# A two-block transformer on one core: the wait of all engines behind attention dropped in two layers, with other orders at the stage starts

### Which function is being tuned?

```python
for l in range(2):                                   # x is 512 x 1024
    x = x + 0.5 * swiglu(rmsnorm(x, ffn1_norm[l]), ffn1_wg[l], ffn1_wu[l], ffn1_wd[l])
    h = rmsnorm(x, mix_norm[l]) @ w_in[l]            # "mixer inputs"
    o = concat(mla(h_a), nsa(h_b), diff(h_c))        # attention of three kinds, width 1024
    x = x + o @ w_out[l]                             # output projection
    x = x + 0.5 * swiglu(rmsnorm(x, ffn2_norm[l]), ffn2_wg[l], ffn2_wu[l], ffn2_wd[l])
x = rmsnorm(x, final_norm)
proj = rms_norm(x, norm1_w) @ w_in_2                 # "second inputs": 20 feature chunks, 6 of tokens
q, k = rms_norm by head(aq), rms_norm by head(ak)    # "head norms", on the first 8 chunks
x = x + concat(dilated_attention(q, k, av), hgrn2(...)) @ w_out_2
x = x + expert_choice_moe(rms_norm(x, norm2_w), ...) # 16 experts
```

### Which lines change?

- `meet` between attention and the output projection is gone in both layers. TensorE has its own function for that projection (`mixed`): it reads the chunks of the attention output in the order in which they are made, waits for each one, does the first two products up to the last chunk before it waits for that, and starts in bank 6. It still waits first for the low parts of the first two pieces.
- In the mixer and second inputs the high part of the third piece is made before the parts of x, not after its squares.
- `first_pair` puts the matmul with ones behind the low terms of both products, not of the first.
- In the second inputs the head norms come three features later, the two token buffers are swapped, and the high part of the first token piece is made at feature 17, not after all features.

```diff
@@ -340,7 +340,7 @@
     HEAD_RMS, FINAL_RMS = [view(4096, T), view(4608, T)], view(5120, T)
     HEAD_SQ = [view(16384 + T * n, T) for n in range(4)] + [sq[:, 0], sq[:, 1]]
     RCOL, G12 = small[:, 96:100], small[:, 104:112]
-    TOKENS_HI = [rounded("token_cols0", "prob", 0, 4 * T), rounded("token_cols1", "mix", 16384, 4 * T)]
+    TOKENS_HI = [rounded("token_cols0", "mix", 16384, 4 * T), rounded("token_cols1", "prob", 0, 4 * T)]
     LB, OMLB, LBT = small[:, 32:40], small[:, 40:48], small[:, 48:56]
     XIN = view(0, 8192, a=KC)
     HTOK = view(8192, 4096, a=NT)
@@ -623,7 +623,7 @@
     per_layer = 2 * FFN_ITEMS + MIX_ITEMS
     base_second = LAYERS * per_layer
     base_moe = base_second + SECOND_ITEMS
-    STAGES_BEFORE_ROUTER = 2 * LAYERS + 5
+    STAGES_BEFORE_ROUTER = LAYERS + 5
     STAGES_BEFORE_MOE = STAGES_BEFORE_ROUTER + 3
 
 
@@ -822,11 +822,7 @@
                     pool.wait_ge(piece_high, c.next(piece_high))
                     pool.tensor_tensor(q["lo"], q["raw"], q["hi"].bitcast(F32), ALU.subtract).then_inc(piece_split, 1)
 
-            low(0, 1)
-            meet(pool, c, "pool")
-            low(2, 3)
-            for n in range(4, KC):
-                low(n)
+            low(*range(KC))
             up_low(base, 0)
             up_low(base, 1)
             down_low(base, 0)
@@ -972,7 +968,6 @@
 
             high(0)
             high(1)
-            meet(act, c, "act")
             for n in range(KC + 1):
                 if n + 2 < KC:
                     high(n + 2)
@@ -1133,12 +1128,11 @@
                 act.activation(TURNED_VALUES[t], bank[6 + t % 2].rearrange("p (i n) -> p i n", i=NT), ACT.Copy).then_inc(values_act, 1)
 
             queries, keys = mla_groups(l)
-            high(0, 1)
+            high(0, 1, 2)
             for k in range(KC):
                 x_part(k, COL_MIX + 8 * l, h_hi, down_used)
             for k in range(KC):
                 x_square(k)
-            high(2)
             x_root()
             latents = queries["src"] + keys["src"]
             for n, (v, squares) in enumerate(latents):
@@ -1187,6 +1181,8 @@
                 if q["first"]:
                     arrived(q["item"])
                 if n == FEATURES:
+                    act.wait_ge(head_sums, 8)
+                elif n == FEATURES + 1:
                     act.wait_ge(prod_ready, done + FEATURES)
                 elif n > FEATURES + 1:
                     act.wait_ge(prod_ready, done + pieces_[n - 1][0])
@@ -1205,33 +1201,34 @@
             act.wait_ge(up_ready, c.next(up_ready, 0))
             high(0)
             high(1)
+            high(2)
             act.wait_ge(gains_ready, 1)
             for k in range(KC):
                 act.wait_ge(down_used, c.next(down_used))
                 act.activation(h_hi[:, k], x[:, k], ACT.Copy, scale=G12[:, k:k + 1]).then_inc(x_high, 1)
             for k in range(KC):
                 square(k)
-            high(2)
             x_root()
             act.wait_ge(mean_ready, c.next(mean_ready))
             act.activation(FINAL_RMS, FINAL_RMS, ACT.Sqrt).then_inc(root_ready, 1)
             for n in range(FEATURES):
                 if n + 3 < FEATURES:
                     high(n + 3)
-                if n < 8:
-                    act.wait_ge(taken_dve, evicted + n + 1)
-                    act.wait_ge(head_sums, max(n - 5, 0))
-                    act.activation(HEAD_SQ[n % 6], SECOND_FEATURES[n], ACT.Square).then_inc(head_squared, 1)
-                if 5 <= n < 13:
-                    act.wait_ge(head_mean, n - 4)
-                    act.activation(HEAD_RMS[(n - 5) % 2], HEAD_RMS[(n - 5) % 2], ACT.Sqrt).then_inc(head_root, 1)
-                if n == 13:
+                if 3 <= n < 11:
+                    act.wait_ge(taken_dve, evicted + n - 2)
+                    act.wait_ge(head_sums, max(n - 8, 0))
+                    act.activation(HEAD_SQ[(n - 3) % 6], SECOND_FEATURES[n - 3], ACT.Square).then_inc(head_squared, 1)
+                if 8 <= n < 16:
+                    act.wait_ge(head_mean, n - 7)
+                    act.activation(HEAD_RMS[n % 2], HEAD_RMS[n % 2], ACT.Sqrt).then_inc(head_root, 1)
+                if n == 16:
                     act.wait_ge(for_act, c.next(for_act))
                     act.activation(LBT, LBT, ACT.Exp).then_inc(for_dve, 1)
+                if n == 17:
+                    high(FEATURES)
                 if n > 16:
                     act.wait_ge(taken_dve, evicted + n)
                     act.activation(SECOND_FEATURES[n - 1], SECOND_FEATURES[n - 1], ACT.Silu)
-            high(FEATURES)
             high(FEATURES + 1)
             act.wait_ge(taken_dve, evicted + FEATURES)
             act.activation(SECOND_FEATURES[-1], SECOND_FEATURES[-1], ACT.Silu)
@@ -1389,7 +1386,7 @@
                         pe.wait_ge(x_low, c.next(x_low))
                     last = mm(o, w_hi(k), lo[:, k], start=False, stop=k == KC - 1)
                 last.then_inc(ready[n], 1)
-                if n == 0 and sums:
+                if n == len(outs) - 1 and sums:
                     x_sums()
 
         def norm(groups, into=bank[7]):
@@ -1551,6 +1548,34 @@
             for n in range(6, 9):
                 c.skip(w_in[(b + n) % SLOTS], 16)
 
+        def mixed(b):
+            jobs, order = mixed_out(b), (6, 7, 3, 4, 5, 0, 1, 2)
+            freed, taken = c.at.get(o_done.name, 0) - KC, c.at.get(taken_dve.name, 0)
+
+            def terms(n, at):
+                for a in at:
+                    if n == 0:
+                        pe.wait_ge(o_done, freed + a + 1)
+                    for part, (w, r) in enumerate(jobs[n]["terms"][3 * order[a]:3 * order[a] + 3]):
+                        last = mm(bank[4 + (n + 2) % 4], w, r, start=a + part == 0, stop=a + part == KC + 1)
+                if at[-1] == KC - 1:
+                    last.then_inc(prod_ready, 1)
+
+            pe.wait_ge(piece_split, c.next(piece_split, 2))
+            c.skip(w_in[b % SLOTS], 16)
+            terms(0, range(KC - 1))
+            terms(1, range(KC - 1))
+            terms(0, [KC - 1])
+            terms(1, [KC - 1])
+            for n in range(2, KC):
+                pe.wait_ge(piece_split, c.next(piece_split))
+                if jobs[n]["piece"]["first"]:
+                    c.skip(w_in[jobs[n]["piece"]["item"] % SLOTS], 16)
+                if n > 3:
+                    pe.wait_ge(taken_dve, taken + n - 3)
+                terms(n, range(KC))
+            c.skip(taken_dve, KC)
+
         def second_inputs(b):
             jobs = second_jobs(b)
             act0, dve0 = c.at.get(taken_act.name, 0), c.at.get(taken_dve.name, 0)
@@ -1578,12 +1603,12 @@
                     x_sums()
                     pe.wait_ge(x2_summed, KC - 1)
                     mm(bank[6], ones, SQ_SUM2, start=True, stop=True).then_inc(sums2_ready, 1)
-                if 5 <= n < 13:
-                    pe.wait_ge(head_squared, n - 4)
-                    pe.wait_ge(head_mean, max(n - 6, 0))
-                    if n < 7:
+                if 8 <= n < 16:
+                    pe.wait_ge(head_squared, n - 7)
+                    pe.wait_ge(head_mean, max(n - 9, 0))
+                    if n < 10:
                         pe.wait_ge(root_ready, c.next(root_ready, 0) + 1 + LAYERS * 3)
-                    mm(bank[6 + n % 2], cst(C_BLK, P), HEAD_SQ[(n - 5) % 6], start=True, stop=True).then_inc(head_sums, 1)
+                    mm(bank[6 + n % 2], cst(C_BLK, P), HEAD_SQ[(n - 8) % 6], start=True, stop=True).then_inc(head_sums, 1)
                 if n == FEATURES - 1:
                     pe.wait_ge(head_mean, 8)
                     for i in range(NT):
@@ -1708,8 +1733,7 @@
             meet(pe, c, "pe")
             attention(mixer_pairs(), turned_keys(b + MIX_ITEMS))
             pe.drain().then_inc(attended, 1)
-            meet(pe, c, "pe")
-            gemm(mixed_out(b + OUT_ITEM), split=False, into=4)
+            mixed(b + OUT_ITEM)
             ffn(b + MIX_ITEMS, *FFN_X[1])
         second_inputs(base_second)
         meet(pe, c, "pe")
@@ -1934,16 +1958,16 @@
             for n, X in enumerate(SECOND_FEATURES):
                 dve.wait_ge(prod_ready, done + n + 1)
                 V.tensor_tensor(X, bank[n % 6], rms, ALU.mult).then_inc(taken_dve, 1)
-                if 6 <= n < 14:
-                    head_scale(n - 6)
-                if 5 <= n < 13:
-                    dve.wait_ge(head_sums, n - 4)
-                    V.tensor_scalar(HEAD_RMS[(n - 5) % 2], bank[6 + n % 2], 1.0 / 64, EPS, ALU.mult, ALU.add).then_inc(head_mean, 1)
-                if n == 13:
+                if 9 <= n < 17:
+                    head_scale(n - 9)
+                if 8 <= n < 16:
+                    dve.wait_ge(head_sums, n - 7)
+                    V.tensor_scalar(HEAD_RMS[n % 2], bank[6 + n % 2], 1.0 / 64, EPS, ALU.mult, ALU.add).then_inc(head_mean, 1)
+                if n == 15:
```

(7 more changed lines are left out.)

### Where does the old version spend its time?

One profiled execution on the slowest core, in us unless ns is written; L12 is line 12 of the kernel. 1 busy time (PEld: TensorE's weight loads), 2 busy tenths in 40 slices (PEclk: granted clock), 3 DMA queues, 4 the chain that ended last, 5 costly groups with the idle time before them and its releaser, 6 DMA issues. The chain is left out here.

```text
span 3403.1 us, 43319 instructions
## 1 busy us (share of the span) xinstructions
PE 3096.0 (91%) x16564; PEld 2345.2 (69%) x16564; DVE 1763.8 (52%) x2693; ACT 920.1 (27%) x1627; POOL 1161.6 (34%) x687
## 2 busy tenths in 40 slices
PE   8999999989999999999998999989866765998998
PEld 6888666668888788876666788867856754644444
DVE  7666635746666766663565666656157823011111
ACT  4222323532221322232343222232263322111110
POOL 4444254444443444434444444423334431000000
PEclk9999999999999999999889999989985686999999
DMA  4222120023222222213001322212200011699997
GB/s 187 100 104 92 56 112 19 2 75 112 93 92 98 88 93 97 106 56 112 19 1 56 112 94 100 103 54 93 93 38 1 1 38 56 255 423 421 426 425 333
DMA packets 40028, 411.32 MB, mean 121 GB/s; under 512 B 4432, under 2 KB 4688, under 8 KB 6992
## 3 DMA queue, kind: packets, MB, share of 16 engines
q1 hardware_dynamic: 39744, 408.02, 30.6%
q0 software_dynamic: 144, 1.38, 0.1%
HBM read 407.28 MB, written 2.10 MB: 120 GB/s over the span
## 5 line engine op out<-in xcount | busy, mean ns | idle before, releaser
L803 POOL TENSOR_TENSOR ffn_parts<-ring,ffn_parts 128x2048 fp32r<-128x2048 f32 x88 | 407.3, 4629 | 771.4 <-ACT ffn_parts L913 771.4
L2090 DVE SCALAR_TENSOR_TENSOR x<-banks,x 128x512 f32<-128x512 f32 x704 | 475.3, 691 | 329.1 <-PE banks L1623 328.7
L1802 PE MATMUL banks<-experts,tokens 128*64 128x256 f32 x2048 | 276.5, 386 | 49.5 <-DMA experts<-moe_w 47.2
L1802 PEld LDWEIGHTS banks<-experts,tokens 128*64 128x64 f32 x2048 | 151.5, 137 | 169.1 <-DMA experts<-moe_w 67.8
L1612 PE MATMUL banks<-x_parts_high,ffn_parts 128*128 128x512 f32 x672 | 264.3, 393 | 0.0
L1611 PE MATMUL banks<-x_parts_high,ffn_parts 128*128 128x512 f32 x672 | 264.1, 393 | 0.0
L1610 PE MATMUL banks<-h_lo,ffn_parts 128*128 128x512 f32 x672 | 261.7, 389 | 2.6 <-POOL ffn_parts L803 2.6
L1610 PE MATMUL banks<-x_parts_low,ffn_parts 128*128 128x512 f32 x672 | 263.5, 392 | 0.0
L1611 PE MATMUL banks<-h_hi,ffn_parts 128*128 128x512 f32 x672 | 261.4, 389 | 0.0
L1612 PE MATMUL banks<-h_hi,ffn_parts 128*128 128x512 f32 x672 | 261.4, 389 | 0.0
L913 ACT ACTIVATE ffn_parts<-ring 128x2048 fp32r<-128x2048 f32 x88 | 168.6, 1916 | 287.7 <-PE banks L1612 287.7
(11 more groups left out here) (371 smaller groups left out, 6743.7 us busy)
## 6 DMA issues: line engine op xcount, KB each, us to landing
experts<-moe_w SPq DMA_DIRECT2D x128, 1536.0 KB, 12.4
ring<-ffn_w SPq DMA_DIRECT2D x88, 1536.0 KB, 6.3
ring<-mix_w SPq DMA_DIRECT2D x24, 1536.0 KB, 6.3
ring<-second_w SPq DMA_DIRECT2D x16, 1536.0 KB, 6.3
x<-x_in SPq DMA_DIRECT2D x8, 256.0 KB, 7.7
out<-x SPq DMA_DIRECT2D x8, 256.0 KB, 2.4
table<-const_in POOLq DMA_DIRECT2D x1, 1344.0 KB, 9.7
const<-const_in SPq DMA_DIRECT2D x1, 480.0 KB, 12.4
```

The source lines that it names most:

```text
L803: pool.tensor_tensor(s[:, 1], w, s[:, 0].bitcast(F32), ALU.subtract).then_inc(up_split, 1)
L1802: last = mm(o, xs[:, k, half], w[:, k], start=k == 0, stop=k == KC - 1, skip_group_check=True)
L2090: V.scalar_tensor_tensor(x[:, q], bank[4 + q % 4], scale, x[:, q], ALU.mult, ALU.add).then_inc(down_used, c.one(down_used))
```

### How fast was the old version?

| | before |
|---|---|
| measured time, median of 3 | 3403.53 us (3401.18 to 3409.32) |
| profiled execution, its own time | 3404.84 us |
| its span | 3403.1 us |
| TensorE (PE) busy | 3096.0 us, 91% |
| VectorE (DVE) busy | 1763.8 us, 52% |
| GpSimd (POOL) busy | 1161.6 us, 34% |
| ScalarE (ACT) busy | 920.1 us, 27% |
| mean granted TensorE clock | 0.944 |

### Did it help?

Change in run time: -0.31%.

The changed kernel takes 3397.60 us (median of 19 executions, 3387.35 to 3403.23) where the kernel before, run beside it, takes 3407.71 us (3401.18 to 3413.84). The ratio is 0.9969, with a 95% interval of 0.9962 to 0.9976: some 10 us less, where 17 were forecast, and 3397.6 lies outside the range of 3381 to 3393.

What follows compares the result with a forecast made beforehand. The prediction took TensorE to bound every stage touched, so only its own waits count: 14.8 (second inputs) + 0.8 (barrier) + 1.5 (mixer inputs) = 17 us less, 3386.5 us, range 3381 to 3393.

Steps and rivals of the forecast that it cites:

- The second inputs gain 14.8 us: Second inputs: the waits of 5.47 and 5.67 us and some 1.6 us of slow clock go, together about 14.8 us.
- The barrier behind attention is worth 0.4 us in each layer, and the new order of chunks nothing: Between attention and output projection: barrier worth 0.8 us in all; new chunk order hides nothing, the last chunk being made before.
- The mixer inputs gain 0.5 to 1 us each: Mixer inputs: 2.18 us wait filled, 3.17 us wait hangs on the root; 0.5 to 1 us per layer, 1.5 in all.
- The head norms are on no path: Second inputs: the head norms were on no path, so no time was put for their move three features later.
- In the FFNs the later sum costs nothing, as 1/rms is needed only 11 us later: FFNs: the later matmul with ones was claimed to cost nothing, as 1/rms is needed only 11 us later.
- the later sums as a danger: Slower case: late head norms hold up second inputs, with later FFN sums cost 20 us, for 3407 us; slower given 0.02.

### Why was the prediction right in its gains and wrong in its sum?

The main cause of the measured 10 us is the second inputs (the projection behind the second layer, `second_inputs`). Two waits of TensorE are gone there, 5.47 us for the third piece of the weights and 5.67 us for the first token piece, the first with a matmul with ones that comes that much earlier, the second with the slow clock behind it. The stretch from the last down product of the FFN ahead to the fourth piece fell from 39.18 to 32.53 us, the one from there to the second attention from 182.43 to 173.75 us. Done alone in the kernel before, the third piece's high part made ahead of x gave 3399.24 us and the swapped token buffers 3400.53 us, beside 3406.61 us: 7.4 and 6.1 us.

What took part of it back is the later matmul with ones in `first_pair`, the sum of squares from which 1/rms is made. Moved alone it made the kernel before slower, 3412.31 beside 3406.97 us, ratio 1.0018 (1.0007 to 1.0030).

- *The second inputs gain 14.8 us.* Right. The forecast put the fourth piece 7.5 us earlier and the tokens 7.3; with each part alone those stretches fell by 7.6 and 7.5 us. In the changed kernel the first fell by 6.65, at a granted clock of 0.87 in it where the third piece alone had 0.93.
- *The barrier behind attention is worth 0.4 us in each layer, and the new order of chunks nothing.* Right by the trace: the gap behind attention went from 7.84 to 7.46 us. The kernel before with only this part changed took 3406.39 beside 3406.97 us, ratio 1.0002 (0.9993 to 1.0012), which can't tell 0.8 us from nothing. TensorE still waits for GpSimd's low parts of the first two pieces, made from high parts that ScalarE starts after the last chunk of attention; with that chunk ready first there is nothing to read ahead of it.
- *The mixer inputs gain 0.5 to 1 us each.* Right for the part that made it: with the third piece early alone the stretch fell by 1.0 us in both layers (30.54 and 30.51 to 29.53). The wait ahead of the fourth piece hangs on the root and takes up what is filled ahead of it. In the changed kernel, where the matmul with ones is later too, the stretch took 30.74 us in layer 1 and 27.91 in layer 2, at granted clocks of 0.89 and 1.00; with that matmul late in these inputs and early in the FFNs it took 29.5 us in both, so its place costs nothing here.
- *The head norms are on no path.* Right: with the matmuls with ones put back and the norms at their old features the changed kernel took 3379.65 us, with the norms at the new ones 3379.47 us.
- *In the FFNs the later sum costs nothing, as 1/rms is needed only 11 us later.* This is the step that failed. The 11 us are the second up product, which TensorE has to do ahead of the first down product, and the chain from the sum to that down product was taken to be shorter. Behind the first output projection it is 14.3 us long (764.14 to 778.47), and the down product already waited 0.38 us for its end in the kernel before. A sum 1.8 us later is then a down product 1.8 us later: the wait became 2.2 us behind both output projections and 1.14 us in the first FFN, where there was none. In the FFN that opens the second layer the up product waits for GpSimd instead: what the filled wait ahead of the sum gave (2.40 to 0.58 us) turned into a longer wait for GpSimd (1.76 to 3.54 us), with a slower clock behind it. Moved alone, the sum made the four FFNs 5.0 us longer; the measured time rose by 5.3 us, with an interval of 2.4 to 10 us. The forecast did name the later sums as a danger, together with the head norms, at 20 us, but put nothing for them in its sum.

What made the chain long is one row that the forecast passed over: VectorE's subtraction for the first hidden chunk took 4.95 us, where the operations of the same size just ahead of it took 0.68 and 0.69, because it started 0.2 us behind a subtraction of 4.59 us on GpSimd and ended 0.56 us after it. With GpSimd's start held back behind it in the changed kernel, it took 0.69 us, and the first down product came 11.95 us behind the matmul with ones without a wait; the 4.6 us then fell on a later product of VectorE (3.70 us instead of 1.51), and the kernel was no faster, 3401.45 beside 3397.60 us. The Trainium skill, "SBUF — State Buffer", section "SBUF: two separate sides", says that VectorE and GpSimd share a port pair which the one that starts first holds for its whole instruction, also against a VectorE operation with both inputs in SBUF, if GpSimd's reads SBUF. This trace agrees: inside GpSimd's next subtraction (777.78 to 780.64 us) a product of VectorE with one input in PSUM took 0.68 us (at 778.29), and the one behind it with both in SBUF took 1.52 us (at 779.67) and ended 0.55 us after GpSimd's.

The account does not close by waits alone. With the sums put back the changed kernel took 3379.47 us, 17 to 18 us less than with them late, and the FFN stretches hold 8.4 of them. Some 3.1 of these 8.4 are a low clock in one FFN of the changed kernel's profiled execution and not the sum: the FFN that opens the second layer took 372.91 us there, but 369.75 and 369.76 us in two other kernels with the sum late, and 369.25 to 369.30 in the eight with it early. Of the rest a part shows where no such matmul stands: in the profiled executions the recurrence and what follows up to the experts took 350.77 us at a granted clock of 0.74, against 355.96 us at 0.72. The kernels with these sums put back have executions at a mean granted clock of 0.950 to 0.952 with 3375 to 3382 us and others at 0.941 to 0.944 with 3390 us and more. At 0.944 one execution with the sums and the head norms put back took 3390.48 us, three with the sums put back in the FFNs alone 3393.35 to 3393.95 us, and three of the changed kernel 3395.95 to 3399.50 us: 2 to 9 us less, which fits the direct price of 5. What decides which level an execution gets is left open. The high one came in five of five with all sums put back, three of four with the head norms put back too, one of six with the sums put back in the FFNs alone, and in one of six of the kernel before with only the third piece early and the token buffers swapped; that the sums in the mixer inputs have a part in it is possible with so few executions, not shown.

So the forecast of 17 us lacks a step that it counted as free and that costs 5 us, which leaves 12 where 10 were measured. That the change without the later sums measured 27 us less and not 17 was forecast by nothing and goes with the higher clock. The kernel before also proved 4 us slower than the three executions on record, which lies in the miss of 11 us against the absolute time.

### What carries over to other kernels?

Before a matmul is called "free because its result is needed later", follow the chain from it to the product that uses it, with the durations that this place shows, and look whether that product already waits: a wait of 0.38 us says that the slack is zero. An elementwise operation of VectorE with both inputs in SBUF that started behind one of GpSimd ended 0.55 to 0.56 us after GpSimd's in all three cases looked at here (4.95, 3.70 and 1.52 us instead of 0.69), and holding GpSimd back only moved the block to a later one. A barrier is worth what its last arrival costs over the data waits that stand behind it: here 0.4 us of a gap of 7.8 us.

### What did the runs show of the hardware that was not expected?

- The same attention code took 157.6, 161 or 168 us in layer 1 from one profiled execution to the next, at granted clocks of 0.96, 0.93 to 0.94 and 0.88 to 0.89, and 161 or 167 to 168 us in layer 2. A comparison of single traces over a whole kernel is blurred by that. The FFN that opens the second layer repeats to 0.05 us in the eight kernels with the early sum (369.25 to 369.30 us), but the same stretch took 369.75, 369.76 and 372.91 us in the three with the late one.
- Behind one and the same wait of 2.75 us, at the start of that stretch, the granted clock over some 7 us was 1.00, 0.76 or 0.57 in three kernels (the sum moved alone, the kernel before, the changed kernel).
- Executions of one kernel can fall 13 us apart with the mean granted clock at 0.952 or 0.944 (3377.35 and 3390.48 us), with the same instructions.
- The first matmuls behind the wait of 5.67 us ahead of the tokens start 0.21 us apart, at a granted clock of 0.50 over 3.5 us, and later ones 0.12 us, at 0.97: the two levels of 1.2 and 2.4 GHz. So this wait cost about 1.6 us more than its length; the swap of the token buffers gave 7.5 us for it.
